# One-layer hybrid decoder trunk: squares of the recurrent heads split in two fp32r halves in front of their totals

## The chip, the cores and the metric

The kernel runs on one core of a Trainium2 chip. The metric is device time in microseconds (us) from launch to end. Before the change it takes 2501.66 us, the median of three runs (2501.6 to 2503.6).

## What is computed

One layer over 2048 tokens of width 1024. First a mixer of two groups of heads side by side: four gated recurrent heads (HGRN2, width 128 each) and eight sliding-window attention heads (width 64, two key heads). Then cross attention to 256 memory tokens, then an MLP of width 4096 with squared ReLU. The change sits in the head norm of the recurrent heads, the line `head_rms` below:

```python
def head_rms(t, g):
    return t * lax.rsqrt(jnp.mean(t * t, axis=-1, keepdims=True) + EPS) * g.astype(jnp.float32)
...
    (outs) -> o : (B, S, 4 heads, 128)
    gate = jax.nn.silu(g.astype(jnp.float32)).reshape(B, S, H, HG_DV)
    return (head_rms(o, norm_g) * gate).reshape(B, S, HG_WIDTH)
...
h = h + concat(hgrn2_group(...), swa_group(...)) @ w_out
h = h + memory_cross_attention(rms_norm(h), rms_norm(mem), ...)
a = relu(rms_norm(h) @ mlp_up);  h = h + (a * a) @ mlp_down
```

## The kernel before

**Stages.** After a setup of some 47 us the mixer runs to about 817 us, in four blocks of 512 tokens (block 0 to block 3; they begin at about 47, 250, 455 and 640 us). Cross attention and the MLP follow up to the end of the span. Activations lie transposed: features on 128 partitions, 512 tokens in the free dimension.

**Products in fp32r.** TensorE multiplies fp32r operands at one pass a matmul, and fp32 operands at several. A product that needs more precision than one fp32r pass is made of three: each operand is split into a high half (a copy rounded to fp32r) and a low half (what is left), and hi x hi, lo x hi and hi x lo are added up in one bank. For a weight panel ScalarE makes the high half (`whi`, L1109) and GpSimd the low half in four pieces of 256 columns (`wlo`, L411), in block 0 only; SyncE stores these lows, and blocks 1 to 3 load them. One panel's product is `make` (L1506, L1509, L1516): 24 matmuls of 512 columns, cut in thirds of eight that the order can place apart. The hi x lo third (L1516) is the last one.

**The head norm of a recurrent head.** When the four output matmul groups of a head have filled a bank (L1607, L1609), ScalarE squares it into `sqsum` (`hg_square`, L1171, 128 x 512, fp32). TensorE multiplies the squares with a matrix of ones (`hg_total`, L1482, fp32), so that each column of the bank TOTAL holds the sum on every partition. TOTAL is one bank; the next user must wait until ScalarE has read it. ScalarE reads it in four steps (`rms`, L1058 mean, L1059 logarithm, L1061 exponential, L1065 square), VectorE does a Newton step (`newton`, L1228 and L1230, first part of `hg_end`) and then scales and gates the head (L1391, L1394). The same TOTAL and the same `rms` also serve the norms of the attention heads' queries (`sw_norm`, TensorE L1490: eight matmuls of two columns), between the totals of the recurrent heads. L1490 waits for `r_ln` of the total in front of it, that is for the second of the four ScalarE steps (L1059).

**What sets the order.** A table ORDERS has for each engine one string of steps for each block, by hand; the engines run them in order, and semaphores join them. Letters: `L` hg_total (L0 to L3, one a head), `Q` hg_square, `E` hg_end, `n` sw_norm, `m3.1` the second third of panel 3's product, `V` the transposes of the attention values (L1619), `c` scores (TensorE L1646, VectorE L1449, ScalarE L1186: maximum and exponentials of a query tile), `x` scaling of the exponentials (L1461 to L1466 on VectorE), `u` the transposes of the scaled ones (L1658 on TensorE, their copy L1198 on ScalarE), `p` the product with the values (L1668), `w` the split of a weight panel, `j` and `f` gate work on VectorE (L1284 to L1333), `s` the recurrent heads' scores (L1590), `M` the first product of the cross attention's weights (L1529, L1532). A step of ScalarE that stands behind another one in the string can't overtake it, however early its data are there. GpSimd's string has only panels' lows in block 0, is empty in blocks 1 and 2, and holds one cross-attention panel (`X`) in block 3.

## Time and profile before

| | |
|---|---|
| time, median of 3 runs | 2501.66 us (2501.6 to 2503.6) |
| profiled execution: its own time | 2495.6 us |
| profiled execution: span of the trace | 2493.8 us |
| mean granted clock of TensorE | 0.998 of full speed |
| TensorE (PE) busy | 2454.1 us, 98% |
| VectorE (DVE) busy | 1735.3 us, 70% |
| ScalarE (ACT) busy | 1136.4 us, 46% |
| GpSimd (POOL) busy | 880.0 us, 35% |

A busy time is the sum over the engine's instructions; the shares are averages over stages that have different limits. Where an engine waits, the profile names what released it. Two details matter for the reading. TensorE's matmuls are pipelined: the trace gives a 512-column matmul some 0.39 us, while the next one starts 0.227 us after it, so the pace is read from the starts. And the fp32 matmul of the totals leaves two records for each total.

### The profile page before, as it was taken

How to read it: one execution, taken by the hardware profiler on the slowest of the kernel's cores; microseconds unless marked ns; L12 is line 12 of the kernel's file. 1: busy time of each engine (PE TensorE's matmuls, PEld its weight loads, DVE VectorE, ACT ScalarE, POOL GpSimd, SP SyncE). 2: the span in 40 equal slices, each digit the busy share in tenths (PEclk: the TensorE clock that was granted, in tenths of full speed). 3: DMA queues.
4: the chain of work that ended last, by engine and by line, in shares of the span. 5: the costliest groups of instructions: out<-in, count | busy, mean ns of one | idle time of the engine just before them, and what ended most of it. 6: DMA issues, size and time to landing. Idle time of an engine off the chain costs nothing.

```text
span 2493.8 us, 39390 instructions
## 1 busy us (share of the span) xinstructions
PE 2454.1 (98%) x14110; PEld 2014.8 (81%) x14110; DVE 1735.3 (70%) x3014; ACT 1136.4 (46%) x2164; POOL 880.0 (35%) x1018
## 2 busy tenths in 40 slices
PE   7999999999999999999999999999999999999999
PEld 5878788888887788788878888788888888888887
DVE  6899788788678474766677767876664545565765
ACT  5575566676666456546653223522232232323231
POOL 1433100000000552564337768476673222222222
PEclk9999999999999999999999999999999999999999
DMA  4442643543532531752343343232348653445664
GB/s 188 169 138 94 210 131 114 204 142 115 206 131 94 199 132 46 254 177 85 106 165 119 131 177 111 92 135 102 123 146 292 201 150 114 141 127 150 209 198 137
DMA packets 189187, 371.54 MB, mean 149 GB/s; under 512 B 14273, under 2 KB 80321, under 8 KB 187073
## 3 DMA queue, kind: packets, MB, share of 16 engines
q1 hardware_dynamic: 183840, 359.51, 43.4%
q10 hardware_dynamic: 5152, 9.51, 1.0%
q8 instruction: 114, 1.87, 0.3%
q14 instruction: 81, 0.66, 0.1%
HBM read 286.71 MB, written 79.89 MB: 147 GB/s over the span
## 4 chain that ended last, share of the span: by engine, by line
PE 64%; DVE 2%; issue 1%; DMA 1%; ACT 1%; POOL 0%; DVEq 0%; ACTq 0%; SPq 0%; POOLq 0%
PE bank L3228 8%; PE bank L3226 8%; PE bank L3230 8%; PE bank L3206 7%; PE bank L3203 7%; PE bank L3202 7%; PE bank L2145 4%; PE bank L2140 4%; PE bank L2141 4%; PE bank L2192 1%; PE bank L2171 1%; PE bank L2182 1%; PE bank L2120 1%; PE bank L3181 0%; PE bank L3186 0%
## 5 line engine op out<-in xcount | busy, mean ns | idle before, releaser
L411 POOL TENSOR_TENSOR wlo<-raw,whi 128x256 fp32r<-128x256 f32 x372 | 312.3, 871 | 942.6 <-ACT whi L1113 520.5
L1506 PE MATMUL bank<-hi,whi 128*128 128x512 f32 x704 | 284.5, 404 | 1.8 <-ACT fg L1076 1.8
L3230 PE MATMUL bank<-hi,wlo 128*128 128x512 f32 x896 | 276.0, 389 | 0.0
L3228 PE MATMUL bank<-lo,whi 128*128 128x512 f32 x896 | 276.0, 389 | 0.0
L3226 PE MATMUL bank<-hi,whi 128*128 128x512 f32 x896 | 276.0, 389 | 0.0
L1509 PE MATMUL bank<-lo,whi 128*128 128x512 f32 x704 | 275.6, 392 | 0.2 <-DVE lo L1257 0.2
L3017 DVE TENSOR_TENSOR lo<-h,hi 128x1024 fp32r<-128x1024 f32 x80 | 124.4, 1554 | 172.9 <-ACT hi L2781 172.9
L2712 POOL TENSOR_TENSOR wlo<-h,whi 128x256 fp32r<-128x256 f32 x160 | 126.8, 815 | 300.0 <-ACT whi L2773 300.0
L2140 PE MATMUL bank<-hi,whi 128*128 128x512 f32 x504 | 202.7, 402 | 1.7 <-DVE h L2033 1.3
L2141 PE MATMUL bank<-lo,whi 128*128 128x512 f32 x504 | 196.8, 390 | 0.0
L3226 PEld LDWEIGHTS bank<-hi,whi 128*128 128x128 f32 x896 | 168.3, 188 | 34.8
L3230 PEld LDWEIGHTS bank<-hi,wlo 128*128 128x128 f32 x896 | 168.3, 188 | 34.8
L3228 PEld LDWEIGHTS bank<-lo,whi 128*128 128x128 f32 x896 | 168.3, 188 | 34.8
L2693 POOL TENSOR_TENSOR wlo<-raw,whi 128x256 fp32r<-128x256 f32 x166 | 151.0, 935 | 123.0 <-ACT whi L2722 115.3
L2773 ACT ACTIVATE whi<-h 128x512 fp32r<-128x512 f32 x80 | 50.6, 632 | 286.8 <-PE bank L3230 268.6
L1516 PE MATMUL bank<-hi,wlo 128*128 128x512 f32 x704 | 178.1, 395 | 0.0
L2693 POOL TENSOR_TENSOR m_xlo<-raw,m_xhi 128x256 fp32r<-128x256 f32 x174 | 165.0, 981 | 0.0
L2722 ACT ACTIVATE whi<-raw 128x512 fp32r<-128x512 f32 x87 | 54.5, 629 | 230.5 <-DMA raw<-w_mlp 186.3
L1506 PEld LDWEIGHTS bank<-hi,whi 128*128 128x128 f32 x704 | 132.3, 188 | 32.5 <-issue 2.9
L1509 PEld LDWEIGHTS bank<-lo,whi 128*128 128x128 f32 x704 | 132.5, 188 | 29.0 <-issue 2.2
L1516 PEld LDWEIGHTS bank<-hi,wlo 128*128 128x128 f32 x704 | 130.8, 188 | 28.9 <-issue 2.2
L3202 PE MATMUL bank<-hi,whi 128*128 128x512 f32 x348 | 136.0, 391 | 1.6 <-issue 1.6
(401 smaller groups left out, 5562.1 us busy)
## 6 DMA issues: line engine op xcount, KB each, us to landing
h<-hidden_scratch SPq DMA_DIRECT2D x96, 512.0 KB, 4.2
raw<-w_mix SPq DMA_DIRECT2D x88, 512.0 KB, 4.3
raw<-w_cross SPq DMA_DIRECT2D x64, 512.0 KB, 3.6
raw<-w_mlp SPq DMA_DIRECT2D x64, 512.0 KB, 4.6
wlo<-mixer_lows_scratch SPq DMA_DIRECT2D x60, 512.0 KB, 3.9
hidden_scratch<-hT SPq DMA_DIRECT2D x116, 256.0 KB, 2.1
h<-w_mlp SPq DMA_DIRECT2D x112, 256.0 KB, 3.0
mixer_lows_scratch<-wlo SPq DMA_DIRECT2D x22, 512.0 KB, 2.9
```

The lines of the kernel that those rows point to most:

```text
L411: last = pool.tensor_tensor(wlo[:, i, cols], raw[:, i, cols], whi[:, i, cols].bitcast(F32), ALU.subtract)
L1506: pe.matmul(out, w, hi[:, k, :], start=k == 0, stop=False)
L1509: pe.matmul(out, w, lo[:, k, :], start=False, stop=False)
L1516: last = pe.matmul(out, wlo[:, i % 2, k * P:(k + 1) * P], hi[:, k, :], start=False, stop=k == KT - 1)
L2140: pe.matmul(out, w, hi[b][:, k, :], start=k == 0, stop=False)
L2141: pe.matmul(out, w, lo[b][:, k, :], start=False, stop=False)
L2693: last = pool.tensor_tensor(lo_tile[:, cols], source(half, n, w)[:, cols], hi_tile[:, cols].bitcast(F32), ALU.subtract)
L3202: pe.matmul(acc, hi_tile[:, cols], parts(half, m, k)[0], start=k == 0, stop=False)
L3203: pe.matmul(acc, hi_tile[:, cols], parts(half, m, k)[1], start=False, stop=False)
L3226: pe.matmul(down_bank(i)[:], wh[:, cols], xh[:, i % 2, :], start=K == 0, stop=False)
L3228: pe.matmul(down_bank(i)[:], wh[:, cols], xl[:, i % 2, :], start=False, stop=False)
L3230: last = pe.matmul(down_bank(i)[:], wl[:, cols], xh[:, i % 2, :], start=False, stop=K == KD - 1)
```

## The change

1. The squares go to `mean` and no longer to `sqsum`. ScalarE then waits for its own square and copies it into `sqhi` (fp32r). As `mean` is also the first target of `rms`, the square now waits until VectorE's Newton step of the total before has read it (`r_new`).
2. GpSimd gets a new step `K` (hg_total_low): `sqlo` = `mean` - `sqhi`, 128 x 512, in fp32r.
3. The total is two fp32r matmuls on a fp32r copy of the ones (`ones_r`, made once in the setup by VectorE): one of `sqhi`, and one of `sqlo`, which waits for `K`.
4. In every block the totals stand about a third of a product later in TensorE's string, and behind `V` or the scores where they stood ahead of them. ScalarE's `L` moves behind one neighbour as well. GpSimd's string gets a `K` for each of the 16 heads.
5. VectorE's `sem_inc` on a counter `scores_begun`, which nobody waits for, is dropped (64 times), and three constant matrices that nobody reads (`dup0`, `dup1`, `rot`; 128 x 128 each) are no longer loaded.

```diff
-        sqsum = sb("sqsum", [P, TB])
+        sqhi = sb("sqhi", [P, TB], F32R)
+        sqlo = sb("sqlo", [P, TB], F32R)
+        ones_r = sb("ones_r", [P, P], F32R)
...
+                    elif step[0] == "hg_total_low":
+                        pool.wait_ge(h_sqhi.sem, h_sqhi.at(blk, step[1]))
+                        pool.tensor_tensor(sqlo[:], mean[:], sqhi[:].bitcast(F32), ALU.subtract).then_inc(h_sqlo.sem, 1)
...
-                        act.activation(sqsum[:], OUT[:], ACT.Square).then_inc(h_sq.sem, 1)
+                        big = [i for i, r in enumerate(RMS) if not is_small(r)]
+                        n = big.index(RMS.index(("hg_total", h)))
+                        before = big[n - 1] - (0 if n else len(RMS))
+                        act.wait_ge(r_new.sem, r_new.at(blk, 2 * before + 1))
+                        act.activation(mean[:], OUT[:], ACT.Square).then_inc(h_sq.sem, 1)
+                        act.wait_ge(h_sq.sem, h_sq.at(blk, h))
+                        act.activation(sqhi[:], mean[:], ACT.Copy).then_inc(h_sqhi.sem, 1)
...
+            dve.tensor_copy(ones_r[:], c("ones"))
...
-                        dve.sem_inc(a_begun, 1)
...
-                        pe.wait_ge(h_sq.sem, h_sq.at(blk, step[1]))
-                        total(blk, step, c("ones"), sqsum[:])
+                        n = RMS.index(step)
+                        pe.wait_ge(h_sqhi.sem, h_sqhi.at(blk, step[1]))
+                        pe.wait_ge(r_ln.sem, r_ln.at(blk, n - 1))
+                        pe.wait_ge(n_ln.sem, n_ln.at(blk, 0 if n >= BEFORE_NORM and has_next(blk) else -1))
+                        pe.matmul(TOTAL[:], ones_r[:], sqhi[:], start=True, stop=False)
+                        pe.wait_ge(h_sqlo.sem, h_sqlo.at(blk, step[1]))
+                        pe.matmul(TOTAL[:], ones_r[:], sqlo[:], start=False, stop=True).then_inc(r_tot.sem, 1)
```

Of the table ORDERS, GpSimd's rows in short (the rows of blocks 1 to 3 follow in the order block 1, 2, 3):

```diff
-        "w1 w2 w3 w4 w5 w6 w7 w8 w9 w10 w11 w12 w13 w14 w15 w16 w17 w18 w19 w20 w21 w22",
-        "",
-        "",
-        "X",
+        "w1 w2 w3 K0 w4 w5 w6 w7 w8 w9 w10 w11 K1 w12 w13 w14 K2 w15 w16 w17 w18 w19 K3 w20 w21 w22",
+        "K0 K1 K2 K3",
+        "K0 K1 K2 K3",
+        "K0 K1 K2 X K3",
```

Three places show what the table does. The first is TensorE in block 0, around the first recurrent head's total (L1482 before; L1617 and L1619 after), the attention values' transposes (`vT`: L1619 before, L1624 after) and the first small norm (`hsq`, L1490). Before:

```order
L1516 MATMUL bank<-hi,wlo 128x512 x8
L1482 MATMUL bank<-sqsum,con 128x512
L1619 MATMUL bank<-con,vT 128x128 x4
L1506 MATMUL bank<-hi,whi 128x512
L1509 MATMUL bank<-lo,whi 128x512
L1506 MATMUL bank<-hi,whi 128x512
L1509 MATMUL bank<-lo,whi 128x512
L1506 MATMUL bank<-hi,whi 128x512
L1509 MATMUL bank<-lo,whi 128x512
L1506 MATMUL bank<-hi,whi 128x512
L1509 MATMUL bank<-lo,whi 128x512
L1490 MATMUL bank<-con,hsq 128x2 x4
```

After, from the same third of a product on (its row L1516 is left out):

```order
L1624 MATMUL bank<-con,vT 128x128 x4
L1506 MATMUL bank<-hi,whi 128x512
L1509 MATMUL bank<-lo,whi 128x512
L1506 MATMUL bank<-hi,whi 128x512
L1509 MATMUL bank<-lo,whi 128x512
L1506 MATMUL bank<-hi,whi 128x512
L1509 MATMUL bank<-lo,whi 128x512
L1506 MATMUL bank<-hi,whi 128x512
L1509 MATMUL bank<-lo,whi 128x512
L1617 MATMUL bank<-sqhi,ones_r 128x512
L1619 MATMUL bank<-sqlo,ones_r 128x512
L1490 MATMUL bank<-con,hsq 128x2 x4
```

The total moved behind the transposes and four pairs of the product, and the small norm, which waits for that total's logarithm, now stands directly behind it. It is the same in blocks 1 and 3; in block 2 two thirds of a product stay between them.

The second place is GpSimd in block 0, the lows of panels 14 and 15 and the third head's `K` (`wlo` are the lows of a panel, L411 before and L399 after; L1005 is `K`). Before:

```order
L411 TENSOR_TENSOR wlo<-raw,whi 128x256 [waits panel_low_stored_or_loaded_1,product_ready,panel_hi_ready]
L411 TENSOR_TENSOR wlo<-raw,whi 128x256 x3
L411 TENSOR_TENSOR wlo<-raw,whi 128x256 [waits panel_low_stored_or_loaded_0,product_ready,panel_hi_ready]
L411 TENSOR_TENSOR wlo<-raw,whi 128x256 x3
L411 TENSOR_TENSOR wlo<-raw,whi 128x256 [waits panel_low_stored_or_loaded_1,product_ready,panel_hi_ready]
L411 TENSOR_TENSOR wlo<-raw,whi 128x256 x3
```

After:

```order
L399 TENSOR_TENSOR wlo<-raw,whi 128x256 [waits panel_low_stored_or_loaded_1,product_ready,panel_hi_ready]
L399 TENSOR_TENSOR wlo<-raw,whi 128x256 x3
L399 TENSOR_TENSOR wlo<-raw,whi 128x256 [waits panel_low_stored_or_loaded_0,product_ready,panel_hi_ready]
L399 TENSOR_TENSOR wlo<-raw,whi 128x256 x3
L1005 TENSOR_TENSOR sqlo<-mean,sqhi 128x512 [waits hg_squares_step]
L399 TENSOR_TENSOR wlo<-raw,whi 128x256 [waits panel_low_stored_or_loaded_1,product_ready,panel_hi_ready]
L399 TENSOR_TENSOR wlo<-raw,whi 128x256 x3
```

`K2` stands ahead of the lows of panel 15, so these now also wait for the third head's squares.

The third place is ScalarE near the end of block 0: the exponentials of the query tiles 12 to 15 (`s_sb` and `stat`, two rows a tile) and the fourth head's `rms` (four rows from `mean` on). Before:

```order
L1186 ACTIVATE s_sb,stat<-s_sb,stat 128x256 x2
L1190 ACTIVATE stat<-stat,sink 128x2
L1058 ACTIVATE mean<-bank,eps 128x512
L1059 ACTIVATE guess<-bank,eps 128x512
L1061 ACTIVATE guess<-guess 128x512
L1065 ACTIVATE rstd<-guess 128x512
L1186 ACTIVATE s_sb,stat<-s_sb,stat 128x256 x2
L1190 ACTIVATE stat<-stat,sink 128x2
```

After:

```order
L1186 ACTIVATE s_sb,stat<-s_sb,stat 128x256 x2
L1190 ACTIVATE stat<-stat,sink 128x2
L1186 ACTIVATE s_sb,stat<-s_sb,stat 128x256 x2
L1190 ACTIVATE stat<-stat,sink 128x2
L1052 ACTIVATE mean<-bank,eps 128x512
L1053 ACTIVATE guess<-bank,eps 128x512
L1055 ACTIVATE guess<-guess 128x512
L1059 ACTIVATE rstd<-guess 128x512
```

The `rms` moved from between tiles 13 and 14 to between tiles 14 and 15. In block 3, at the mixer's end, TensorE's L3 moves from in front of `u14` to behind `M0`, and ScalarE's from in front of `u14` to behind it.

## Rows read from the trace of the kernel before

**Rows 1.** The page: busy time of each engine.

```profile
PE 2454.1 (98%) x14110; PEld 2014.8 (81%) x14110; DVE 1735.3 (70%) x3014; ACT 1136.4 (46%) x2164; POOL 880.0 (35%) x1018
```

**Rows 2.** Blocks 0, 1 and 3: stretch, length, busy PE, PEld, DVE, ACT, POOL, clock.

```profile
47.00:250.00 203.00, 195.70 (x1624) 159.68 (x1622) 177.43 (x379) 118.23 (x243) 80.26 (x96) 0.98 0.39 135
250.00:455.00 205.00, 203.57 (x1720) 165.72 (x1717) 171.02 (x461) 131.52 (x291) 9.56 (x12) 1.00 0.45 149
...
640.00:817.00 177.00, 170.76 (x1587) 140.48 (x1586) 135.65 (x369) 107.41 (x239) 5.31 (x7) 0.99 0.44 153
```

**Rows 3.** Timeline, block 0's first total: start us, us, engine, line, work, [idle before].

```profile
102.07 1.02 PE L1482 MATMUL bank<-sqsum,con 128*128 128x512 f32 x2
...
102.93 0.60 PE L1619 MATMUL bank<-con,vT 128*128 128x128 f32 x4
...
103.13 0.69 ACT L1058 ACTIVATE mean<-bank,eps 128x512 f32<-128x512 f32 x1 [0.26 <-PE bank L1482]
...
103.60 0.39 PE L1509 MATMUL bank<-lo,whi 128*128 128x512 f32 x1
...
103.72 0.68 ACT L1059 ACTIVATE guess<-bank,eps 128x512 f32<-128x512 f32 x1
...
103.83 0.40 PE L1506 MATMUL bank<-hi,whi 128*128 128x512 f32 x1
...
105.22 0.95 PE L1490 MATMUL bank<-con,hsq 128*128 128x2 f32 x8
...
105.75 0.69 DVE L1228 TENSOR_TENSOR rstd<-rstd,mean 128x512 f32<-128x512 f32 x1 [1.69 <-ACT rstd L1065]
```

**Rows 4.** The line of the squares: duration ns min/median/max; who waited (us, times).

```profile
L1171 ACT ACTIVATE sqsum<-bank x16: 570/597/601, 98.4 to 805.5; 128x512 f32<-128x512 f32 x16
...
  PEld bank L1482: 2.7, 8
```

**Rows 5.** The line of a fp32r copy: duration ns min/median/max.

```profile
L1047 ACT ACTIVATE hi<-hT x32: 612/616/649, 223.2 to 798.7; 128x512 fp32r<-128x512 f32 x32
```

**Rows 6.** Timeline, GpSimd in block 0: one piece of 256 columns; panel 15's four.

```profile
91.77 0.74 POOL L411 TENSOR_TENSOR wlo<-raw,whi 128x256 fp32r<-128x256 f32 x1
...
200.60 3.76 POOL L411 TENSOR_TENSOR wlo<-raw,whi 128x256 fp32r<-128x256 f32 x4 [4.23 <-ACT whi L1109]
```

**Rows 7.** VectorE's waits, 106 to 187 us, behind that of rows 3: total, times, longest.

```profile
DVE stat L1461 <- ACT stat L1190: 0.4, 1, 0.4
```

**Rows 8.** Timeline, block 0's third square and what follows it.

```profile
206.47 0.57 ACT L1171 ACTIVATE sqsum<-bank 128x512 f32<-128x512 f32 x1
...
212.09 0.29 DVE L1331 COPY h<-h 128x256 f32<-128x256 f32 x1
...
213.99 1.98 PE L1516 MATMUL bank<-hi,wlo 128*128 128x512 f32 x8
```

**Rows 9.** Timeline, the end of block 0.

```profile
255.36 0.54 DVE L1449 CUSTOM_DVE_ANT_0 s_sb<-bank,con,nsink 128x256 f32<-128x256 f32 x1
...
257.47 0.49 ACT L1186 ACTIVATE s_sb<-s_sb,stat 128x256 f32<-128x256 f32 x1
...
258.64 0.58 ACT L1198 ACTIVATE pT<-bank 128x512 f32<-128x512 f32 x1
...
260.06 0.15 DVE L1461 TENSOR_TENSOR stat<-stat 128x2 f32<-128x2 f32 x1
...
266.99 0.83 DVE L1331 COPY h<-h 128x256 f32<-128x256 f32 x1
...
272.19 1.97 PE L1668 MATMUL bank<-pT,vsw 128*64 128x128 f32 x32 [1.43 <-DVE h L1391]
```

**Rows 10.** Timeline, the mixer's end in block 3.

```profile
809.49 0.67 ACT L1058 ACTIVATE mean<-bank,eps 128x512 f32<-128x512 f32 x1
...
812.10 0.69 DVE L1228 TENSOR_TENSOR rstd<-rstd,mean 128x512 f32<-128x512 f32 x1 [0.64 <-ACT rstd L1065]
...
814.45 1.97 PE L1668 MATMUL bank<-pT,vsw 128*64 128x128 f32 x32 [0.73 <-ACT pT L1198]
```

More of the change, by code:

```diff
@@ L325, in constants @@
     ones64 = np.kron(np.eye(2), np.ones((SW_D, SW_D))).astype(np.float32)
-    dup = np.zeros((2, P, P), np.float32)
-    for kv in range(2):
-        for d in range(SW_D):
-            dup[kv, kv * SW_D + d, d] = 1
-            dup[kv, kv * SW_D + d, SW_D + d] = 1
-    rot = np.zeros((P, P), np.float32)
     half = ROT // 2
     inv = np.float32(ROPE_THETA) ** (-(np.arange(half, dtype=np.float32) * np.float32(2.0) / np.float32(ROT)))
-    for base in (0, SW_D):
-        for i in range(half):
-            rot[base + half + i, base + i] = -1
-            rot[base + i, base + half + i] = 1
     freq = np.repeat(inv, P // half).reshape(P, 1).astype(np.float32)
@@ L353, in constants @@
     win0 = np.where(band & (kj >= P), 0.0, -1e30).astype(np.float32)
-    return np.concatenate([ident, ones, ones64, dup[0], dup[1], rot, lm, win0, win, freq], 1)
+    return np.concatenate([ident, ones, ones64, lm, win0, win, freq], 1)
 CON = {}
 _at = 0
-for _n, _w in (("ident", P), ("ones", P), ("ones64", P), ("dup0", P), ("dup1", P), ("rot", P),
+for _n, _w in (("ident", P), ("ones", P), ("ones64", P),
                ("lm", NL * CHUNK), ("win0", 2 * P), ("win", 2 * P), ("freq", 1)):
@@ L819, in mixer @@
         h_o = signal("hg_output_ready", HEADS * NCH // 2)
-        h_sq = signal("hg_squares_ready", HEADS)
+        square_step = signal("hg_squares_step", 2 * HEADS)
+        h_sq, h_sqhi = (Step(square_step, n, 2) for n in range(2))
+        h_sqlo = signal("hg_squares_low_ready", HEADS)
         h_y = signal("hg_normed", HEADS)
@@ L842, in mixer @@
         low_moved = [sems.enter_context(nc.semaphore(f"panel_low_stored_or_loaded_{i}")) for i in range(2)]
-        a_begun = sems.enter_context(nc.semaphore("scores_begun"))
         last_turn = NBLK - 1
@@ L1016, in _ @@
             turn(-1, order("POOL", ROW_FIRST))
-            turn(0, order("POOL", ROW_0))
-            turn(NBLK - 1, order("POOL", ROW_3))
+            for blk, row in enumerate((ROW_0, ROW_1, ROW_2, ROW_3)):
+                turn(blk, order("POOL", row))
         @block.scalar
```

64 rows, old and new, of tables (ORDERS, STEP_NAMES) are left out of this document.

## The prediction

> **What bounds the kernel now.** I read the page's busy times first: TensorE is busy 98% of the span, VectorE 70%, GpSimd 35% [rows 1]. The change is confined to the mixer, so the next view is the windows by block [rows 2]. The reader is to see two kinds of block. In blocks 1 to 3 TensorE is busy for nearly all of the stretch (203.57 of 205.00 in block 1, 170.76 of 177.00 in block 3): there every pass taken off it can count. In block 0 it stands still for 7.3 of 203 us, while VectorE works for 177 and GpSimd, which has the panels' lows to make, for 80: there VectorE sets the pace. The third view is the timeline around a total [rows 3], the fourth the lists of waits.
>
> **The gain on TensorE.** A fp32 total takes its slot from 102.07 to 102.93, so 0.86 us. One fp32r matmul of 512 columns takes 0.23 (starts at 103.60 and 103.83) [rows 3], and the new total is two of them, 0.46. That is 0.40 less for each of 16 totals, 6.4 in all, if nothing else is late. The rest is about what is.
>
> **The way to the low half.** Before, a total needed the square only, 0.60 us [rows 4]; that line kept TensorE waiting for 2.7 us at 8 totals. Now a copy follows, 0.62 [rows 5], and then GpSimd's subtraction of 512 columns. No row has one of that width. Twice a lone piece of 256 is 2 x 0.74 = 1.5; beside VectorE, 2 x 3.76 / 4 = 1.9 [rows 6]; one piece alone, 0.7, is the lower end, and 2.4 the upper (two pieces at a quarter above 0.94 each). I take 1.4, nearest to the lone pieces, as they overlap at their ends. With 0.15 for the three hand-overs the low half is ready 0.62 + 1.4 + 0.15 = 2.2 us after the square. A third of a product, eight matmuls, gives 8 x 0.23 = 1.8 of cover, and the high half's pass 0.2 more. So a total that was just in time stays so to within 0.3 us, and the eight that waited wait a little again; at 1.9 for the subtraction each of them would wait 0.7.
>
> The Trainium skill's GPSIMD Engine Reference (section Elementwise — side-by-side cycle accounting) gives about 2.6 cycles an element for a two-input operation; at its 1.2 GHz that is an estimate of 1.1 us for 512 columns. The rows say more, 0.74 for 256. By the page the waits would vanish, some 1.5 us less in all.
>
> **The small norm behind the first total.** In blocks 0, 1 and 3 the norm n1 now stands directly behind L0. It waits for the second of ScalarE's four steps. In block 0 the first step begins at 103.13, 0.20 after the total's slot ended, the second at 103.72 and takes 0.68; n1 ran at 105.22, not held up, since a third of a product lay between [rows 3]. Now L0 ends at about 104.95: V from 102.07 (about 0.6 with the first gap behind it), 1.8 of product, 0.46 of total. The first step begins at 105.0, the second ends at 106.3. TensorE stands for 1.3 to 1.5 us in front of n1, and n1 is 1.1 later than before, the saved 0.40 counted. Nothing on TensorE can pass n1, so in blocks 1 and 3, where TensorE is the bound, this is +1.1 each. In block 2 two thirds of a product stay in between and L0's 0.40 is a gain.
>
> **Block 0: VectorE waits longer.** VectorE's Newton step of the first head began at 105.75 after 1.69 us of waiting for ScalarE's fourth step [rows 3]. The wait is real, so whatever delays this chain delays VectorE one for one: ScalarE's first step goes from 103.13 to about 105.0, +1.9. From there to 187 us VectorE has one other wait, of 0.4 [rows 7], which takes 0.4 of it. At the block's end TensorE waits for VectorE (1.43 us [rows 9]), so the delay passes to it, and the passes saved in block 0 are hidden. I count **+1.5**.
>
> **Block 0: GpSimd beside VectorE.** K0 falls into VectorE's wait: nothing. K1 runs beside a VectorE without gaps; two-operand work there is slowed. A copy of 256 columns took 0.29 at 212.09, without GpSimd, and 0.83 at 266.99, beside it [rows 8, 9]. K1 is about a third of a panel's lows; I count **+0.4** (0 to 0.9).
>
> K2 is worse. It stands ahead of the lows of panel 15. These ran from 200.60 to 204.36 [rows 6]; the third square ends at 207.04 [rows 8], the copy at 207.7, K2 at 209.2, and only then do the lows follow, to about 213.1. Their product's last third starts at 213.99 [rows 8], so TensorE just gets them; with each piece at 1.1 it would be 0.3 late. But the contention moves: four pieces now run beside VectorE's joins at 209 to 213 which feed the recurrent scores at 222, and no longer beside gate work after which VectorE had a gap. The row pair above prices it: a copy loses 0.54, and eight or so operations fall in, but a part was paid before. I count **+1.7**, between 0 and 3. It also makes the store of these lows and, behind it on SyncE, the load of panel 17 some 9 us later. ScalarE then splits that panel two or three us later and holds a take-out and a copy of transposes behind it; I count nothing, since its idle time up to the recurrent scores covers that, and up to 1 us if it doesn't.
>
> The same reference (section Specifications) says that GpSimd shares its memory interface with VectorE and contends with two-input instructions and with fast modes; the trace agrees, 0.29 against 0.83. Its section Engine selection would put such a subtraction on VectorE; no run here shows that version.
>
> **Block 0: the fourth total.** ScalarE's `rms` of the last head moves behind tile 14's exponentials. Tile 14 can't start before VectorE's maxima (255.36 + 0.54 = 255.9); a tile's exponentials take 258.64 - 257.47 = 1.2 [rows 9], the four steps 105.75 - 103.13 = 2.6 [rows 3]. So tile 15's exponentials end at 255.9 + 1.2 + 2.6 + 1.2 = 260.9 instead of 258.6. VectorE wanted them at 260.06 [rows 9]. That is +0.8, and the chain behind it (joins, Newton step, gate) releases the block's last product at 272.19, where TensorE waited 1.43 for it [rows 9]: **+0.8**.
>
> **Blocks 1 to 3.** Each total's 0.40, less the waits. Block 1: L0 +1.1, L1 -0.4, L2 -0.3, and L3 nothing, since the longer square chain holds tile 12's exponentials: **+0.4**. Block 2: L0 -0.4, L1 +0.1 (the copy delays a panel's take-out), L2 and L3 -0.3 each: **-0.9**. Block 3: L0 +1.1, L1 and L2 -0.3 each, and the tail. There VectorE's last Newton step waited 0.64 for ScalarE, whose first step began at 809.49, and the mixer's last product followed at 814.45 [rows 10], as soon as the Newton step, the second one and the scaling (0.7 each) were through. L3 now comes behind a cross-attention third, and ScalarE's steps behind the copy of `u14` (0.6): first step at 810.3, so **+0.8**. Together +1.3. From 817 us on TensorE has no gap that could take it back.
>
> **Nothing.** The counter's increments are no work that VectorE is seen to wait on; dropping them gives 0 to 64 x 0.03 = 2 us where VectorE is the bound, of which I take 0, since the gaps at these tiles are as long as elsewhere. The constants' load is hidden by the setup's other loads (0 to -1). The copy of ones is 0.2 us once, in the setup, behind VectorE's other work there.
>
> **Sum.** Block 0: 1.5 + 0.4 + 1.7 + 0.8 = 4.4. Blocks 1 to 3: 0.4 - 0.9 + 1.3 = 0.8. In all +5.2 on the profiled execution's 2495.6 us, so 2500.8 there. The median of the runs stands 6.1 above that execution; the difference is carried over: 2501.66 + 5.2 = **2506.9 us**.
>
> **Rivals.** A, all is hidden: the subtraction takes 1.1 or less, n1's wait is made up by later slack, and block 0 gives back what it loses at its own waits. For it speaks that 7.3 us of TensorE's idle time lie in block 0, against it that VectorE has only 0.4 to give from 106 to 187. -6.4, so 2495.3.
> B, only the first total's price is carried: K2, K1 and the fourth total fall into gaps that the +1.5 has opened before them, as a chain that is late once meets its next wait with less to lose. Block 0 +1.5, blocks 1 to 3 +0.8: 2504.0. For it: in block 0 TensorE and VectorE both have idle time, 7.3 and 25.6 us [rows 2]; against it: where one waits for the other, that one is late as well.
> C, slower by far: GpSimd runs K beside VectorE in blocks 1 to 3 too, where its string was empty and VectorE is busy 83% of block 1. With K at 1.9 and above, ten of the twelve totals there wait 0.5 more, from a price of 1.5 on: +5 on top, 2512. For it: 0.94 a piece for panel 15's lows; against it: VectorE is slowed, too, only while K lasts.
> That the change does not do what it says is no rival: the passes are in the order.
>
> **How the numbers follow.** Forecast 0.44, A 0.12, B 0.26, C 0.18. What a measurement can tell here from no change is 0.2%, 5.0 us: faster means under 2496.7, slower over 2506.7. Faster: three quarters of A, 0.09. Slower: C and a little over half of the forecast, which lies at that edge, 0.43. The same: B, the rest of the forecast and of A, 0.48. The range reaches from half way to A, 2499, to C's far side, 2513; by the forecast alone it would be 2504 to 2510.
>
> **What would show it.** Right: an idle time of 1.3 to 1.5 us in front of n1 in blocks 1 and 3, released by ScalarE's logarithm; VectorE's wait of 1.69 grown to about 3.6 in block 0; the subtraction at 1.3 to 1.5 us; panel 15's lows ending at 213 plus what block 0 is late; waits of L1617 and L1619 under 0.3 each. Wrong: n1 not waiting, VectorE with new idle time between 110 and 187 us, or a block 0 whose end (the first matmul of block 1) moves by less than 2 us; then B or A holds. C holds if L1619 waits 0.7 or more at most totals.

## The result and the profile after

The changed kernel takes 2523.26 us (median of four runs, 2519.44 to 2528.35): 21.6 more than the 2501.66 before. Against runs of before taken beside it the ratio is 1.0098, with an interval of 1.0086 to 1.011; of 2501.66 us that is 24.5 us, and the experiments below are measured against this figure. The forecast of 2506.9 and its range up to 2513 were too low. The profiled execution of after takes 2526.39 us with a span of 2524.6, that of before 2495.6 and 2493.8, so the two traces differ by 30.8 us; single executions scatter by some us, and each comparison below has its own runs of before.

The page's busy times of after:

```profile
PE 2461.2 (97%) x14110; PEld 2019.7 (80%) x14110; DVE 1743.9 (69%) x3015; ACT 1147.7 (45%) x2180; POOL 901.7 (36%) x1034
```

Against [rows 1] TensorE does 7 us more of work with as many instructions, although the totals are cheaper: matmuls got longer. The windows by block (columns: window, its length, busy time and instructions of PE, PEld, DVE, ACT and, where it has any, POOL, then granted clock, DMA share, GB/s). The limits lie where TensorE begins the last product (`p3`) of each block; first after:

```profile
47.00:280.50 233.50, 218.63 (x1725) 176.79 (x1723) 200.96 (x436) 136.81 (x284) 94.98 (x113) 0.98 0.40 136
280.50:476.00 195.50, 190.31 (x1634) 155.71 (x1634) 156.06 (x413) 120.98 (x260) 5.59 (x4) 0.97 0.43 143
476.00:664.00 188.00, 184.74 (x1633) 151.64 (x1632) 152.77 (x404) 121.37 (x262) 5.34 (x4) 1.00 0.45 148
664.00:844.50 180.50, 167.38 (x1567) 137.88 (x1566) 134.21 (x362) 107.69 (x239) 9.97 (x10) 0.98 0.41 143
```

and before, with limits at the same step:

```profile
47.00:272.20 225.20, 216.47 (x1723) 175.71 (x1722) 198.21 (x435) 133.16 (x279) 89.82 (x108) 0.98 0.41 141
272.20:458.00 185.80, 185.80 (x1632) 151.89 (x1632) 153.13 (x411) 118.20 (x256) 0.00 (x0) 1.00 0.45 148
458.00:643.50 185.50, 185.50 (x1633) 151.95 (x1632) 150.88 (x405) 119.14 (x258) 0.00 (x0) 1.00 0.46 153
643.50:816.40 172.90, 166.66 (x1568) 137.33 (x1567) 131.99 (x362) 105.06 (x235) 4.71 (x6) 0.99 0.43 149
```

The windows of [rows 2] are cut elsewhere: the one from 250 to 455 us still holds the end of block 0, and its 1.4 us of idle time is the wait of block 0's last product at 272.19 [rows 9]. With the blocks cut at their own ends, TensorE's idle time goes from 8.7 to 14.9 us in block 0, from nothing to 5.2 in block 1 (195.50 - 190.31), from nothing to 3.3 in block 2, and from 6.2 to 13.1 in block 3. The granted clock of blocks 1 and 3 is 0.97 and 0.98, where it was 1.00 and 0.99. What ended the idle times in the mixer of after (columns: what waited, what it waited for, us in total, times, longest):

```profile
PE bank L1663 <- ACT pT L1198: 5.8, 6, 2.4
PE bank L1490 <- issue: 4.6, 4, 1.4
PE bank L1673 <- DVE h L1392: 3.1, 2, 2.2
PE bank L1663 <- DVE stat L1461: 2.3, 1, 2.3
PE bank L1529 <- POOLq L1892: 2.3, 1, 2.3
```

The reader is to see the second line, which the prediction had (the small norm n1; "issue" is its wait for the logarithm, whose end no other record marks), and the first and fifth, which it had not. The whole list adds up to 36.4 us, that of before to 14.9. No line of the totals (L1617, L1619) stands among them.

The best view of where the time went needs one number a step: the start of the same matmul in both traces. This table gives, from the starts of the first matmul of each block's first product and of the mixer's last product (`p3`), how much later each kernel's profiled execution is at the end of a stage than at its start, against the trace of before; the last column is what the span adds beyond that. The blocks' first products start at 76.9, 277.8, 463.3 and 647.9 us in the trace of before. The rows below the second are the experiments.

| kernel | setup | block 0 | block 1 | block 2 | block 3 | behind it | span |
|---|---|---|---|---|---|---|---|
| after | 2.8 | 7.2 | 8.0 | 2.6 | 7.7 | 2.6 | +30.8 |
| after, again (e11) | 1.2 | 5.6 | 9.5 | 2.5 | 8.7 | 4.4 | +31.9 |
| e1 new order, old total | 0.8 | 1.4 | 5.4 | 1.1 | 2.3 | -0.2 | +10.9 |
| e2 ScalarE's old order | 2.7 | 5.0 | 1.3 | -0.8 | 7.7 | 1.0 | +16.9 |
| e3 n1 later | 1.4 | 5.5 | 5.1 | 4.1 | 5.9 | 2.0 | +24.0 |
| e4 last subtraction on VectorE | 2.7 | 7.1 | 11.1 | 4.1 | 3.9 | 2.2 | +31.0 |
| e5 split, old order | -0.1 | 3.3 | 2.6 | 4.5 | 6.0 | 1.1 | +17.4 |
| e6 K2 behind panel 15 | 0.5 | 5.1 | 11.1 | 4.1 | 8.7 | 2.8 | +32.2 |
| e7 four edits | 0.2 | 2.6 | 2.5 | -0.8 | 2.0 | 3.7 | +10.2 |
| e8 only part 5 | 0.1 | -1.9 | 0.0 | 0.0 | 1.8 | 4.0 | +4.0 |
| e9 each total placed | 1.1 | 5.0 | -0.5 | -1.1 | 1.6 | 1.9 | +8.0 |
| e10 the same, fp32 totals | 0.8 | 0.9 | 0.1 | 0.0 | 1.2 | 0.6 | +3.6 |
| e12 split in blocks 1 to 3 | 2.9 | -0.4 | -0.6 | -1.0 | -0.6 | 0.8 | +1.2 |

The setup's column says nothing of the change: it lies between -0.1 and 2.9 over kernels that are equal there. e8, whose mixer has the order of before, shows that a block moves by up to 2 us between executions of one order, and what lies behind the mixer by 4. The two executions of after agree within that: 25.4 and 26.3 us in the mixer.

**The subtraction and the totals.** All instances of the subtraction in after (durations min/median/max in ns, first and last start), and the only wait for it, by the weight load:

```profile
L1005 POOL TENSOR_TENSOR sqlo<-mean,sqhi x16: 1271/1304/1572, 102.6 to 830.1; 128x512 fp32r<-128x512 f32 x16
  PEld bank L1619: 0.3, 1
```

1.30 us, and TensorE was held up by it once in 16, for 0.3. The step from square to total was covered.

**Half clock.** TensorE in block 1 at the first total, the small norm and the product behind it (time, duration, what; in brackets the wait):

```profile
308.24 0.40 PE L1617 MATMUL bank<-sqhi,ones_r 128*128 128x512 f32 x1
308.47 0.40 PE L1619 MATMUL bank<-sqlo,ones_r 128*128 128x512 f32 x1
310.27 1.02 PE L1490 MATMUL bank<-con,hsq 128*128 128x2 f32 x8 [1.40 <-issue]
...
311.15 3.66 PE L1516 MATMUL bank<-hi,wlo 128*128 128x512 f32 x8
```

and ScalarE's first two steps there:

```profile
308.90 0.69 ACT L1052 ACTIVATE mean<-bank,eps 128x512 f32<-128x512 f32 x1 [2.58 <-PE bank L1619]
309.49 0.68 ACT L1053 ACTIVATE guess<-bank,eps 128x512 f32<-128x512 f32 x1
```

The two passes start 0.23 apart, the logarithm ends at 310.17, and n1 follows 0.1 later after 1.40 of standing still, all as forecast. But the third of a product behind it (L1516) takes 3.66 where the pace of [rows 3] gives 1.8 and the modelled end 0.2. The clock of these stretches (columns: window, length, busy, granted clock, DMA):

```profile
309.30:311.10 1.80, 0.83 (x8) 1.00 0.89 232
311.10:314.60 3.50, 3.50 (x10) 0.52 0.19 73
```

After the stall TensorE runs 3.5 us at half its clock (1.2 GHz of 2.4), which costs some 1.7 us on top of the stall. Over the span the granted clock is 0.9943 against 0.9979: 14.4 us of clock missing against 5.3, so some 9 of the 30.8 us are half clock, about 7 of them in the mixer. The larger part is waiting: TensorE's idle time in the mixer grew by 21.6 us.

**ScalarE's order.** In block 1 `u5`, transposes on TensorE, waits for ScalarE's take-out of the tile before (L1198). ScalarE of after:

```profile
381.05 0.51 ACT L1186 ACTIVATE s_sb<-s_sb,stat 128x256 f32<-128x256 f32 x1 [3.36 <-DVE stat L1449]
...
382.24 0.67 ACT L1052 ACTIVATE mean<-bank,eps 128x512 f32<-128x512 f32 x1
...
384.71 0.58 ACT L1198 ACTIVATE pT<-bank 128x512 f32<-128x512 f32 x1
```

and TensorE:

```profile
376.38 0.60 PE L1663 MATMUL bank<-con,s_sb 128*128 128x128 f32 x4
...
385.35 0.65 PE L1663 MATMUL bank<-con,s_sb 128*128 128x128 f32 x4 [2.40 <-ACT pT L1198]
```

`L1` now stands behind `c7` in ScalarE's row. The total's two passes began at 378.7, but ScalarE waited 3.36 us for VectorE's maxima of tile 7, did its exponentials, then the four steps of `L1`, and only then took out `u4`, whose transposes had been there since 377. TensorE waited 2.40 for it; in the trace of before there was no wait here. (The first of the two rows of TensorE is `u4`.)

**GpSimd's queue at the mixer's end.** The last subtraction, and the first product of the cross attention (`M0`) on TensorE:

```profile
830.13 1.27 POOL L1005 TENSOR_TENSOR sqlo<-mean,sqhi 128x512 fp32r<-128x512 f32 x1 [15.20 <-ACT sqhi L1171]
```

```profile
833.54 0.79 PE L1529 MATMUL bank<-hi,whi 128*128 128x512 f32 x1 [2.29 <-POOLq L1892]
```

M0 waits for `set_up`, a count that GpSimd raises at the start of its cross-attention part, after a long row of other `sem_inc` (the last of them is L1892). K3 is the last step of GpSimd's row in block 3, so all of these now stand behind it, and K3 waits 15.20 us for the copy of the fourth head's square. Most of the increments are those of one line (durations in ns, first and last start):

```profile
L1889 POOLq EVENT_SEMAPHORE  x36: 17/17/17, 830.1 to 832.8; - x36
```

There are 44 in all, with those of L1891 and L1892. They do not wait for K3's end: they go from 830.1, when K3's wait is over, to 833.5, about 0.08 us apart, the first of them beside K3's 1.27. In the trace of before the same 44 lay between 788.9 and 792.3, some 15 us ahead of M0, and nobody saw them. The clock behind M0's wait:

```profile
831.00:833.50 2.50, 0.25 (x3) 0.99 0.00 0
833.50:837.00 3.50, 3.46 (x8) 0.52 0.75 267
```

Again half clock, and through it the total, ScalarE's steps and the last Newton step, on which the mixer's end hangs [rows 10], are late.

### The profile page after: what moved, and what is told of

Its sections match the earlier page's. It is cut to its first block, busy times and chain, and to the rows that moved or that the text cites. A ratio compares the mean times of both kernels' runs of the same rounds, so it can differ in the third digit from the quotient of the medians.

```text
span 2524.6 us, 39424 instructions
## 1 busy us (share of the span) xinstructions
PE 2461.2 (97%) x14110; PEld 2019.7 (80%) x14110; DVE 1743.9 (69%) x3015; ACT 1147.7 (45%) x2180; POOL 901.7 (36%) x1034
## 4 chain that ended last, share of the span: by engine, by line
PE 81%; DVE 8%; ACT 4%; issue 4%; DMA 2%; POOL 1%; ACTq 0%; SPq 0%; DVEq 0%; POOLq 0%
PE bank L3231 8%; PE bank L3233 8%; PE bank L3235 8%; PE bank L3211 6%; PE bank L3207 6%; PE bank L3208 6%; PE bank L1506 5%; PE bank L1509 5%; PE bank L1516 5%; PE bank L2145 4%; PE bank L2150 4%; PE bank L2146 4%; PE bank L1590 2%; PE bank L2197 1%; PE bank L2176 1%
## 5 line engine op out<-in xcount | busy, mean ns | idle before, releaser
L399 POOL TENSOR_TENSOR wlo<-raw,whi 128x256 fp32r<-128x256 f32 x372 | 313.2, 874 | 418.7 <-ACT whi L1942 224.3
L1506 PE MATMUL bank<-hi,whi 128*128 128x512 f32 x704 | 284.4, 404 | 5.1 <-ACT fg L1070 1.9
L3231 PE MATMUL bank<-hi,whi 128*128 128x512 f32 x896 | 275.8, 389 | 0.0
L1005 POOL TENSOR_TENSOR sqlo<-mean,sqhi 128x512 fp32r<-128x512 f32 x16 | 21.4, 1335 | 531.6 <-ACT sqhi L1171 531.6
L2145 PE MATMUL bank<-hi,whi 128*128 128x512 f32 x504 | 202.5, 402 | 3.5 <-ACT whi L1942 2.9
L1516 PE MATMUL bank<-hi,wlo 128*128 128x512 f32 x704 | 179.2, 397 | 0.0
L1516 PEld LDWEIGHTS bank<-hi,wlo 128*128 128x128 f32 x704 | 131.6, 189 | 29.1 <-issue 2.0
```

The costliest lines, as they stand in the source:

```text
L399: last = pool.tensor_tensor(wlo[:, i, cols], raw[:, i, cols], whi[:, i, cols].bitcast(F32), ALU.subtract)
L1506: pe.matmul(out, w, hi[:, k, :], start=k == 0, stop=False)
L1516: last = pe.matmul(out, wlo[:, i % 2, k * P:(k + 1) * P], hi[:, k, :], start=False, stop=k == KT - 1)
L2145: pe.matmul(out, w, hi[b][:, k, :], start=k == 0, stop=False)
L3231: pe.matmul(down_bank(i)[:], wh[:, cols], xh[:, i % 2, :], start=K == 0, stop=False)
```

## Experiments

All kernels but e8 start from the changed one. T is the theory that the order costs the time: stalls of steps that now stand directly behind what they wait for, each with half clock behind it, on TensorE, ScalarE and GpSimd. R says that the way square, copy, subtraction is too long for its places. O, which came up after e1, says that the split is free and the order alone costs. Times are medians, ratios are to runs of before on the same chip, with a 95% interval.

**e1, the new order with the old fp32 total.** No copy, no K.

```diff
-                        pe.matmul(TOTAL[:], ones_r[:], sqhi[:], start=True, stop=False)
-                        pe.wait_ge(h_sqlo.sem, h_sqlo.at(blk, step[1]))
-                        pe.matmul(TOTAL[:], ones_r[:], sqlo[:], start=False, stop=True).then_inc(r_tot.sem, 1)
+                        pe.wait_ge(h_sq.sem, h_sq.at(blk, step[1]))
+                        total(blk, step, c("ones"), mean[:])
```

> The changed kernel with all its new rows of the order, but with the fp32 total of the unsplit squares: no copy, no subtraction on GpSimd. Theory T (the order costs: the small norm directly behind the first total, ScalarE's totals behind a neighbour, and stalls that halve TensorE's granted clock for some us): most of the loss stays, 10 to 18 us over the kernel before, of what is gone only the last subtraction in front of the cross attention's first product (4 us). Rival R (the chain square, copy, subtraction is what costs): the loss is gone but for 3 us, so 2500 to 2505 us.

2509.43 us, 1.0041 (1.0027 to 1.0055): the order costs about 10 us without any split (the square keeps its new target `mean` and the wait that comes with it). The waits for n1 are there too (same view as above):

```profile
PE bank L1483 <- issue: 4.2, 3, 1.4
```

By the table block 1 loses 5.4, and the mixer's end 1.2 of block 3's 2.3. R falls as the whole cause; the rest of the 24 us comes with the split in this order.

**e2, ScalarE's rows of before.** TensorE and GpSimd as changed. A piece of block 1's row:

```diff
-c7 L1 u4
+L1 c7 u4
```

> The changed kernel with ScalarE's rows of before; TensorE's and GpSimd's rows stay. T: the steps of 2.6 us at the transposes u5 in block 1, of 1.8 at the scores c0 in block 2, of 1.7 at the end of block 1 and of 1.1 at panel 12 in block 3 go, some with the slow clock behind them: 5 to 9 us less than the changed kernel, 2514 to 2518 us. R: within 3 us of the changed kernel, since the totals are ready no earlier.

2510.73 us, 1.0048 (1.0029 to 1.0066): about 12.5 us of the changed kernel's time are gone, half of it. Blocks 1 and 2 together cost 0.5 instead of 10.5. ScalarE's first step of `L1`, then `u5` on TensorE:

```profile
375.41 0.69 ACT L1052 ACTIVATE mean<-bank,eps 128x512 f32<-128x512 f32 x1 [1.64 <-PE bank L1619]
```

```profile
379.71 0.66 PE L1663 MATMUL bank<-con,s_sb 128*128 128x128 f32 x4 [0.69 <-ACT pT L1198]
```

The steps of L1 now lie in the time in which ScalarE waited for the maxima anyway, and `u5` waits 0.69 instead of 2.40.

**e3, n1 a third of a product later** in blocks 0, 1 and 3. A piece of block 0's row:

```diff
-V m3.0 L0 n1 m3.1
+V m3.0 L0 m3.1 n1
```

> The changed kernel with the first small norm of blocks 0, 1 and 3 one third of a product further back on TensorE. T: the three waits of 1.4 us in front of it go, and with them the half clock behind two of them (1.3 and 1.6 us): 4 to 7 us less than the changed kernel, 2516 to 2519 us. R: the wait moves to the next use of the bank or to VectorE, within 2 us of the changed kernel.

2520.07 us, 1.0087 (1.0072 to 1.0102): some 3 us, with overlapping intervals. The three waits of 1.40 at L1490 are gone (the 0.4 of block 2 stays), and block 1 gives back 2.9. Block 0 gets little: `c0` then waits 1.5 for VectorE, and `u0` starts 2.0 us late with the stall taken away as with it (2.1 in after, the setup taken off), so that VectorE's delay and not the stall sets the pace there. Block 2 lost more than the edit can explain. The 4 to 7 us that T expected did not come.

**e4, the last subtraction on VectorE** behind `c15`, so that GpSimd's row of block 3 ends with the panel `X`.

```diff
-        "K0 K1 K2 X K3",
+        "K0 K1 K2 X",
...
+                    elif kind == "hg_total_low":
+                        dve.wait_ge(h_sqhi.sem, h_sqhi.at(blk, step[1]))
+                        dve.tensor_tensor(sqlo[:], mean[:], sqhi[:].bitcast(F32), ALU.subtract).then_inc(h_sqlo.sem, 1)
```

> The changed kernel with the subtraction of the last head of block 3 on VectorE instead of GpSimd, so that GpSimd's string of the mixer ends as early as before. T: the cross attention's first product no longer waits for GpSimd's counts (2.3 us) and is not at half clock (1.6): 3 to 4 us less than the changed kernel, 2519 to 2520 us. R: the product then waits for the fourth total or for the panel instead, and the time stays within 1.5 us.

2520.14 us, 1.0086 (1.0066 to 1.0106). The place itself came out as T says: M0 has no wait (the step's shift is -0.03 instead of +2.50), and the clock stays up:

```profile
831.00:835.60 4.60, 2.81 (x51) 1.00 0.01 4
```

The subtraction itself is shorter on VectorE, 0.69 us where GpSimd takes 1.30:

```profile
L1457 DVE TENSOR_TENSOR sqlo<-mean,sqhi x1: 692/692/692, 836.1 to 836.1; 128x512 fp32r<-128x512 f32 x1
```

From `u12` to `p3` the tail is 0.9 us longer than before, where it is 5.0 longer in after. Block 3 costs 3.9 instead of 7.7 to 8.7. In this execution half clock fell on more of block 1 (11.1), so its span shows nothing of the gain; the medians show 3 us, which the intervals do not separate from none.

**e5, the split with the old order** on TensorE and ScalarE. GpSimd's row as changed, so K3 stays in front of the counts (M0 waits only 0.5 us there).

```diff
-V m3.0 L0 n1 m3.1
+L0 V m3.0 n1 m3.1
```

> The squares split as in the changed kernel, but TensorE's and ScalarE's rows of before; GpSimd's rows with the subtractions stay. T: each of the 16 totals stands a third of a product earlier and so waits for its low half, 2.2 us less its old slack of 0.05 to 1.5: 1 to 2 us each in blocks 1 to 3, with some half clock behind them, and the 4 us in front of the cross attention; 2515 to 2525 us. A rival theory O (only the order of the table costs, the split is free): 2496 to 2504 us.

2515.88 us, 1.0073 (1.0058 to 1.0088), so O falls: the split is not free where the totals stood. The waits of TensorE:

```profile
PE bank L1619 <- POOL sqlo L1005: 9.8, 12, 1.2
PE bank L1617 <- ACT sqhi L1171: 3.7, 9, 0.6
```

Twelve totals wait for the low half and nine for the high one, 13.5 us together. So where the totals stood, the split costs more than it saves; but even so the kernel is some 6 us faster than the changed one by the ratios (the intervals just touch): moving all of them and their neighbours by one rule gave nothing.

**e6, K2 behind panel 15's lows** in block 0.

```diff
-        "w1 w2 w3 K0 w4 w5 w6 w7 w8 w9 w10 w11 K1 w12 w13 w14 K2 w15 w16 w17 w18 w19 K3 w20 w21 w22",
+        "w1 w2 w3 K0 w4 w5 w6 w7 w8 w9 w10 w11 K1 w12 w13 w14 w15 K2 w16 w17 w18 w19 K3 w20 w21 w22",
```

> The changed kernel with the third subtraction of block 0 behind the lows of panel 15 on GpSimd. T: the wait of 2.4 us at the transposes u9 goes; about 2 of it are given back by p2 already, so 0 to 2 us less than the changed kernel, 2521 to 2523 us. My prediction's reading (the lows beside VectorE's joins cost 1.7): 2521.5 us. R: the third total now waits for its low half instead, and the time is up to 1 us more.

2525.61 us, 1.0107 (1.009 to 1.0124): no gain. In the trace the wait of `u9` in block 0 is gone, and from `m15.0` to `p2` the block is 1.2 to 1.3 us better than in after, e11 and e3. Block 0 as a whole costs 5.1, against 7.2 and 5.6 without the edit; blocks move by up to 2 us by themselves, so this gain can't be told from none in the time.

**e7, the edits of e2, e3, e4 and e6 together** (no other).

```diff
-V m3.0 L0 n1 m3.1
+V m3.0 L0 m3.1 n1
-c7 L1 u4
+L1 c7 u4
-K0 K1 K2 X K3
+K0 K1 K2 X
-K2 w15
+w15 K2
```

> The changed kernel with four edits at once: ScalarE's rows of before, the first small norm a third of a product later in blocks 0, 1 and 3, the last subtraction of block 3 on VectorE, the third one of block 0 behind panel 15's lows. T: the parts add up, 10.5 + 3 + 3.5 + 1 less than the changed kernel, 2503 to 2507 us. R: what is taken away in one place is waited for at the next (the first head's end on VectorE stays 1.9 late in block 0), 2508 to 2512 us.

2505.78 us, 1.0029 (1.002 to 1.0038). About 17 of the 24.5 us are accounted for by four kinds of places. What stays is 2 to 2.6 us each in blocks 0, 1 and 3; in block 3 a wait of 0.98 with half clock behind it:

```profile
812.00:814.00 2.00, 2.00 (x7) 0.50 0.57 195
```

**e8, part 5 alone on the kernel before**: the constants and the counter dropped.

```diff
-        a_begun = sems.enter_context(nc.semaphore("scores_begun"))
...
-                        dve.sem_inc(a_begun, 1)
...
-    return np.concatenate([ident, ones, ones64, dup[0], dup[1], rot, lm, win0, win, freq], 1)
+    return np.concatenate([ident, ones, ones64, lm, win0, win, freq], 1)
```

> The kernel before with nothing but the fifth part of the change: the three constant matrices not loaded and the counter not raised. T: no difference, within 1.5 us of the kernel before, and the first product of the mixer at 47.0 to 47.3 us in its trace. Rival: the first product is 1 us late as in the changed kernel's trace (48.2), since other loads come in another order; then about 1 us more.

2497.98 us, 1.0002 (0.9993 to 1.0011): nothing within 2.8 us either way, as forecast. The table's +4.0 behind the mixer, in code that is the same, is scatter of single executions.

**e9, each total placed by its own neighbours.** TensorE keeps the new place where the low half needs it, and stands between where the next step needs the total; ScalarE as before but for a step in block 0 (`L2`) and two in block 3; e4's and e6's edits. Pieces of blocks 0, 1, 2 and 3 on TensorE:

```diff
-V m3.0 L0 n1 m3.1
+L0 V m3.0 n1 m3.1
-V m2.1 L0 n1
+V L0 m2.1 n1
-m10.2 u4 m11.0 L1 m11.1
+m10.2 L1 u4 m11.0 m11.1
-c6 m10.0 L1 m10.1
+c6 L1 m10.0 m10.1
-V m4.0 L0 n1
+V L0 m4.0 n1
```

> The split kept, each total put where the traces so far show that its low half is ready: in block 0 L0 and L1 where they stood before, L0 of blocks 1 and 3 behind the value transposes and a third ahead of the small norm, L1 of blocks 1 and 2 as before, the others a third later as in the changed kernel; ScalarE's rows of before but for four places; the last subtraction of block 3 on VectorE, the third of block 0 behind panel 15's lows. T: no total and no small norm waits 0.4 us or more, and about 9 of the 16 savings of 0.40 count: 2 to 4 us less than the kernel before. R (the longer chain is always paid somewhere, since the head's end is late): 1 to 4 us more than the kernel before.

2500.72 us, 1.0011 (1.0001 to 1.0022). Blocks 1 and 2 now gain 0.5 and 1.1, though their share of the passes saved is 1.6 each. T expected 2 to 4 us less than before, R 1 to 4 more; R's figure came, from block 0 alone. One total on TensorE still waits, as little as in the changed kernel (four weight loads of the low half, L1622, wait 1.6 us in all):

```profile
PE bank L1622 <- POOL sqlo L1005: 0.3, 1, 0.3
```

Block 0 still costs 5.0. The next experiment has the same order without the split.

**e10, e9's order with fp32 totals**, by e1's edit.

```diff
-                        pe.matmul(TOTAL[:], ones_r[:], sqhi[:], start=True, stop=False)
+                        total(blk, step, c("ones"), mean[:])
```

> The same order as the run with each total placed, but with the fp32 total of the unsplit squares: no copy, no subtraction. T: each total is 0.40 us longer on TensorE, of which the 12 of blocks 1 to 3 count, less some waits that the split had: 2 to 5 us more than that run. R: 0 to 3 us less than that run, as ScalarE and GpSimd have less to do.

2503.24 us, 1.0021 (1.0012 to 1.0029). The median is 2.5 us above e9's; the intervals overlap. The traces differ by block: block 0 costs 0.9 here and 5.0 with the split, blocks 1 and 2 cost 0.1 and 0.0 here and gain with it. About 3.4 of the 4.1 us between the two block 0s are half clock (5.1 us missing against 1.7), most of it behind a small norm that waits 3.32 in e9 and 1.71 here.

The pair shows what else a subtraction does: the VectorE instructions beside it get longer. VectorE in e9, beside K0 (100.91 to 102.26), then the same step here:

```profile
101.15 2.38 DVE L1412 TENSOR_TENSOR ksw<-tcos,rstd 64x512 f32<-64x512 f32 x2
```

```profile
100.86 1.40 DVE L1405 TENSOR_TENSOR ksw<-tcos,rstd 64x512 f32<-64x512 f32 x2
```

In after, 11 of the 16 subtractions have a VectorE instruction beside them that takes 0.3 to 1.1 us longer than in e1, which has no subtraction; together it is 9 us, and the page's busy time grew as much (1743.9 against 1735.3).

**e11, the changed kernel again**, no edit, on the chip of e9 and e10.

> The changed kernel once more, for a second trace. T: the waits (in front of n1, u5 of block 1, c0 of block 2, the first cross-attention product) stand at the same places with the same lengths within 0.1 us, and what differs by 1 to 2 us a place is the half clock behind them; 2519 to 2528 us. A rival: the waits themselves differ from execution to execution.

2526.41 us, 1.0114 (1.0099 to 1.013). The waits that T names stand at the same places and have the same lengths (some others are longer). The small norm n1 in block 0 of e11, then of after:

```profile
107.57 1.02 PE L1490 MATMUL bank<-con,hsq 128*128 128x2 f32 x8 [1.40 <-issue]
```

```profile
109.25 1.08 PE L1490 MATMUL bank<-con,hsq 128*128 128x2 f32 x7 [1.40 <-issue]
```

What TensorE's clock does from this wait on is not the same. A stretch of 4.35 us that begins with n1 in e11, then in after (columns as in the clock's windows above):

```profile
107.57:111.92 4.35, 4.35 (x23) 1.00 0.40 131
```

```profile
109.25:113.60 4.35, 4.35 (x16) 0.61 0.46 134
```

The granted clock is 1.00 in e11 and 0.61 in after. Behind other stalls it is the other way round: block 1 costs 1.5 more in e11 than in after.

**e12, the split only where it gains.** Block 0 has the order of before, fp32 totals and no K; blocks 1 to 3 are those of e9.

```diff
+                        if blk == 0:
+                            pe.wait_ge(h_sq.sem, h_sq.at(blk, step[1]))
+                            total(blk, step, c("ones"), mean[:])
...
-        "w1 w2 w3 K0 w4 w5 w6 w7 w8 w9 w10 w11 K1 w12 w13 w14 w15 K2 w16 w17 w18 w19 K3 w20 w21 w22",
+        "w1 w2 w3 w4 w5 w6 w7 w8 w9 w10 w11 w12 w13 w14 w15 w16 w17 w18 w19 w20 w21 w22",
```

> Block 0 as before (fp32 totals of unsplit squares, rows of before, no subtractions); in blocks 1 to 3 the split with each total placed as in the run before. T: block 0 costs nothing, since VectorE, its bound, gets neither a late first head nor GpSimd's subtractions beside it, and blocks 1 to 3 keep 2.5 us of savings, as the trace of the placed order shows them: 2 to 3.5 us less than the kernel before, beyond the interval or at its edge. Rival: block 0 was not where the rest was lost, and the time is 0 to 3 us over the kernel before, as in the placed order.

2495.98 us against 2499.15, 0.9986 (0.9977 to 0.9995): 3.2 us under before, and by the ratios 28 to 32 under the changed kernel. Its block 1 in the window of [rows 2]:

```profile
250.00:455.00 205.00, 203.25 (x1748) 165.75 (x1747) 172.19 (x455) 133.94 (x293) 15.17 (x16) 1.00 0.45 149
```

Block 1 is at full clock. By the table the mixer is 2.5 us shorter; each block's share lies within what blocks move by themselves, and the claim rests on the medians of the runs. The twelve totals save 12 x 0.40 = 4.8 us of passes, so about half arrives.

## Why the prediction was wrong

The step that failed is the sum for **blocks 1 to 3, "+0.8"**: they cost 18.2 us in the trace of after and 20.7 in e11. Two things in it were wrong: steps of ScalarE and GpSimd that were moved behind a neighbour were put at almost nothing, and a stall of TensorE was put at its own length, with no half clock behind it. Block 0's "+4.4" measured 7.2 and 5.6. Term by term:

- **The gain and the low half: right.** Slot 0.46; the subtraction 1.30 where 1.4 was taken; one wait of 0.3. What it does to VectorE stands under K0 and K1. The Trainium skill's GPSIMD Engine Reference (Elementwise — side-by-side cycle accounting) gave an estimate of 1.1, and the shortest of 16 is 1.27: the measurement decides. C's mechanism, low halves that come late, did not happen, although C's 2512 was the nearest time.
- **n1: the stall right, its price wrong.** Three stalls of 1.40 us, forecast 1.3 to 1.5. Each was put at its own length. In block 1 the steps from L0 to the end of the third behind n1 lost 2.8 instead of 1.1, since TensorE came back at half clock. No term of the sum had a clock in it. That is the first missing cause, some 9 us of the profiled pair over all stalls. e11 against after shows that the stall is fixed and this part is not.
- **ScalarE's moves in blocks 1 to 3: nearly free in the forecast, the largest loss in fact.** L1's -0.4 in block 1 became a wait of 2.40 at `u5`, since `L1` went behind exponentials whose maxima come later; with the half clock behind it the steps from `L1` to past `u5` lost 3.8. The same move of tile 15 in block 0 was priced (+0.8; measured, a wait of 1.1 at `u12` and 0.7 more at the last product), and so the method was at hand; it was not carried over to the other blocks' rows. e2 takes back about half of the whole loss.
- **The tail: the term that was there right, a larger one missing.** L3 behind M0 was put at +0.8, and e4, which has only that, shows +0.9. That M0 itself would wait, because GpSimd's counts for the next stage stand behind K3, was not seen: +2.5, and some 1.7 of half clock after it. e4 shows that too. The queue that the step was moved past was GpSimd's, and its end was not followed into the next stage.
- **E0 in block 0: right in its delay.** ScalarE's first step and VectorE's Newton step:

```profile
107.88 0.69 ACT L1052 ACTIVATE mean<-bank,eps 128x512 f32<-128x512 f32 x1 [2.17 <-PE bank L1619]
```

```profile
110.50 0.69 DVE L1228 TENSOR_TENSOR rstd<-rstd,mean 128x512 f32<-128x512 f32 x1 [2.62 <-ACT rstd L1059]
```

  The execution was 2.84 us late at block 0's start; less that, the first step begins at 105.04 (forecast 105.0), and the Newton step is 4.75 - 2.84 = 1.9 later than in [rows 3], as forecast. At `u0` it is 2.0 to 2.1 in after, e11, e3 and e6 alike. The wait grew only to 2.62, not 3.6, since VectorE came 1.0 later by K0.
- **K0 and K1: too low.** K0 was put at nothing, as it falls into VectorE's wait. It ran ahead of that wait and cost VectorE 1.0 us (the pair of lines at e10 is this step), which the wait then gave back. K1, put at +0.4 (0 to 0.9), cost VectorE 1.1. In blocks 1 to 3 the sum had no such term.
- **K2: the place right, and the way.** The subtraction and the lows of panel 15:

```profile
213.68 1.30 POOL L1005 TENSOR_TENSOR sqlo<-mean,sqhi 128x512 fp32r<-128x512 f32 x1 [11.36 <-ACT sqhi L1171]
214.92 3.39 POOL L399 TENSOR_TENSOR wlo<-raw,whi 128x256 fp32r<-128x256 f32 x4
```

  They end at 218.3; forecast was 213.1 plus what the block was late, which is 5.9 at that place, so 219.0. The lows took 3.39 and not 3.9. One VectorE join, first beside the moved lows and then before the change, and the step of TensorE that came late by it:

```profile
215.18 0.96 DVE L1311 TENSOR_TENSOR h<-hq,fg 128x256 f32<-128x256 f32 x1
```

```profile
208.95 0.42 DVE L1310 TENSOR_TENSOR h<-hq,fg 128x256 f32<-128x256 f32 x1
```

```profile
224.42 0.63 PE L1663 MATMUL bank<-con,s_sb 128*128 128x128 f32 x4 [2.29 <-DVE stat L1461]
```

  VectorE's row had no gap there, and its delay grew from 5.9 to 8.8 us between 214.5 and 224.2. The transposes `u9` came 2.5 us later by it, near the +1.7 (0 to 3) of the forecast, but `u11` and `p2` gave 2.2 of it back, and that was not in the sum. e6 shows 1.2 to 1.3 us in it. Panel 17's late load did hold ScalarE for 1.27 us, as the forecast had it, but it is not what releases `u9`.
- **Part 5: right**, e8. No run shows the 0.03 us an increment in the bound; the trace of before has 0.05 a record, and e8 shows nothing in the time.

The rivals had no case beyond a waiting subtraction on the slow side. Two causes that were named one by one (a step behind a step that it waits for, a queue moved past) each had more places than the ones looked at, and the clock made them dearer. What stays open: why the same stall is followed by half clock in one execution and not in another, and what makes block 0 lose some 4 us with the split even in e9's order. VectorE's longer instructions beside K0 to K3 may be behind the longer wait there (ScalarE waits 4.72 us for VectorE ahead of it in e9 and 3.06 in e10), but no run took them or the order of ScalarE's copies apart.

## What to carry to other kernels

When a table moves a step behind a neighbour, follow that neighbour's own wait in every block's row and on every engine, and follow a queue past its end into the next stage's counts. On a TensorE without gaps a stall of 1.4 us cost twice its length here, in one execution and not in the other, so price it as a range, with and without a stretch at half clock. Look at what runs on VectorE beside a new GpSimd step as well. A cheaper pass with a longer way to it gains only where the step is placed one by one: here 3.2 us of the 6.4, after dropping it in the one block where VectorE sets the pace.

## What the chip showed beside that

Behind the wait of 1.40 in block 1 and that of 2.29 at M0 TensorE's granted clock was 0.52 for 3.5 us; behind the wait of 2.40 at `u5` it was 0.64 on the mean of the next 3.7 us. Behind a wait of 1.40 in e11 it stayed at 1.00. In front of the first and the third, and of that in e11, the engine had been busy without a gap at full clock:

```profile
304.00:308.80 4.80, 4.80 (x24) 1.00 0.38 153
...
385.30:389.00 3.70, 3.65 (x61) 0.64 0.19 72
```

These two are windows of after, the first ahead of n1's wait in block 1, the second behind `u5`'s (columns as in the clock's windows above). Semaphore increments have a price where somebody waits at their end: GpSimd's 44 in front of the cross attention took 3.4 us (830.1 to 833.5), 0.08 each, and the first of them went beside the subtraction that stands ahead of them in the row.
